# A hybrid-mixer and mixture-of-experts layer on one core: six residual row passes move, in halves, from before the experts to the ends of experts 1 to 12

## The chip, the cores and the metric

The kernel runs on one core of one Trainium2 chip. The metric is the device time of one execution in microseconds (us), lower is better; each version is timed in several executions and the median is given. One more execution is profiled, and all rows of a trace come from it.

## The reference

One layer of a diffusion backbone works on 128 context tokens and 256 latent tokens (384 in all, 1024 features). Cut to what matters here:

```python
def _layer(x, mod, init, ...):
    sh1, sc1, g1, sh2, sc2, g2 = jnp.split(mod, 6, axis=-1)
    y, finals = _mixer(x * (1 + sc1) + sh1, init, ...)          # three scan mixers, one output projection
    x = _layer_norm(ALPHA * x + g1 * y, ln1_g, ln1_b)           # first norm
    f = _moe(x * (1 + sc2) + sh2, w_router, b_router, w_gate, w_up, w_down)
    return _layer_norm(ALPHA * x + g2 * f, ln2_g, ln2_b)        # second norm

def _moe(h, ...):                                                # 16 experts, grouped top-2, D_FF = 512
    ...                                                          # routing: softmax, best group, best two, weights
    act = silu(h @ w_gate[e]) * (h @ w_up[e]) * combine[e]
    return sum over e of act @ w_down[e]
```

The residual `ALPHA * x` of the second norm needs the first norm's output in full: `ALPHA * ((x - mean) * rstd * ln1_g + ln1_b)` on all 384 rows. Nothing in the routing or in the experts reads it.

## The kernel before

The 384 rows are three row tiles `i` = 0, 1, 2 of 128 partitions x 1024 columns, kept in `X1`. Each engine runs its own list of instructions, written out by hand; semaphores order them. `step(...)` on VectorE issues an instruction and waits for its own completion; `lo`, `gated` and `tokens_lo` don't wait.

**Output projection, first norm, router (per row tile).** TensorE projects one half of a row tile at a time (`project_last(i, half)`), turns the mixed rows (`turned_rows`: eight transposes and sixteen small matmuls for the router's logits). VectorE mixes a half with the input (`mixed_half`: a product, an addition, statistics), then makes the normalized and modulated rows `H2` (`centred_rows`, `scaled_rows`) and the router's scores (`router_logits`, `selection`). ScalarE takes the square root of the variance, copies the turned rows out of PSUM and takes the exponentials. TensorE's order is: halves (0,0), (0,1), (1,0), turned rows 0, (1,1), (2,0), turned rows 1, (2,1), turned rows 2.

**The residual rows.** For each row tile two passes over 1024 columns in place in `X1`: `centred`, which subtracts the mean and multiplies with the gain `ln1_g`, and `residual`, which multiplies with `ALPHA * rstd` and adds the bias `ALPHA * ln1_b`. Before the change, row tile 0 gets both passes and row tile 1 its first between `selection` and `mixed_half(i, 1)`; the other three stand just before expert 0.

**Routing.** VectorE ranks the experts and makes two selection matrices; TensorE gathers the tokens of experts 0 and 1 with them (`selected`, 96 matmuls); GpSimd scatters all rows to `slot_rows` in HBM, from which the later experts read theirs.

**Experts 0 to 15.** Every weight unit of 128x1024 is split in a high part (ScalarE, `hi`) and a low part (VectorE, `lo`), and TensorE makes three products from them. An expert has twelve units: gate 0 to 3 (of which each expert does its successor's), up 4 to 7, then next gate 8 and 9, down 10 to 13, next gate 14 and 15. High and low parts have four buffers each, so `hi` of a unit waits for TensorE's use of the unit four before. SyncE's queue loads the weights two experts ahead into two sets of slots (`ring`, `ring2`), each piece when `lo` has read the old one. VectorE's experts 2 to 13 are a loop of six turns of two experts (L2348). After expert 0 stand six small instructions of `picks`.

**Norm parameters.** `ln_b` holds four rows: `ln1_g`, `ln1_b`, `ln2_g`, `ln2_b`, each broadcast to 128 partitions. GpSimd's queue loads the last two right after the scatter, and the gains `g2_b` behind them. The last expert's slots (`last_sel`, `last_T`, `pick_diag`) lie over the first two.

**End.** Picked expert rows are mixed with the residual and the second norm is made per row tile (`mixed_rows`, `result`).

Of the kernel before, what the change touches and what calls it, by code (L numbers as in the profile page):

```python
# [29 lines left out]
ALU = mybir.AluOpType  # L30
# [3 lines left out]
P = 128  # L34
D = 1024
KD = D // P
G = 512
# [4 lines left out]
NT = T // P  # L42
SPANS = [(0, SEQ), (SEQ, T)]
H = 4
NE = 16
NG = 4
NPAIR = NE // 2
D_IN = 11 * G + 16
GATE_OFF = 11 * G
ALPHA = 2.0 ** 0.25  # L50
# [35 lines left out]
    "dve wout_used sco_top sco_full hg_start hg_scores hg_taken hg_fwd hg_bwd hg_final kb_T kb_T_sb s_fin s_fin_sb o_ready o_sq o_sum o_rstd o_T yh_done "  # L86
    "o_norm f_abs f_ln m_rows c_T c_cols bc_ready p_exp p_mask zeroed_first kT_ready ke_ready "
    "kT_sb cfin_ready cfin_sb w_ready si_ready qs_ready num_ready ml_scores floor_cols n0_ready h_done h_var h_rstd hn_ready hn_T ym_done "
    "mod2_ready mod_stored g_in yr_done yh_full t_taken y_ready ln_var ln_std h2_ready h2_T h2_T_sb logits_ready "
    "smax_ready sexp_ready mask_ready ranks_ready route_ready "  # L90
    "sg_ready act_ready act_T act_T_sb out_sb hi_ready lo_dve unit_used h_lo hg_hi hg_lo act_lo zero_tile in_zeroed dispatched xg_T "
    "picked_scaled out_tile g2_in g1_in x_ready slot_sel router_sums last_sel last_sel_T last_sel_sb reloaded pick_diag "
# [172 lines left out]
def build(nc, a, outs):  # L265
    with ExitStack() as ctx:
# [3 lines left out]
        S = {n: ctx.enter_context(nc.semaphore(n)) for n in SEMS}  # L270
# [12 lines left out]
        base = (nc.sbuf_base + 31) // 32 * 32  # L283
# [130 lines left out]
        def moe(off, n):  # L414
            return arena[:, off:off + n]

        X1 = moe(0, 3072).rearrange("p (i d) -> p i d", i=NT)
# [2 lines left out]
        g1_b = place("gain1_rows", o_conv + PIECE, 2048).rearrange("p (s d) -> p s d", s=2)  # L420
        sc2_b = [place("scale2_first", o_conv + PIECE + 2048, 1024), moe(8192, 1024)]
        sh2_b = [place("shift2_first", o_conv + PIECE + 3072, 1024), moe(3072, 1024)]
        ln_b = moe(6144, 4096).rearrange("p (v d) -> p v d", v=4)
        g2_b = moe(10240, 2048).rearrange("p (s d) -> p s d", s=2)
        pos2 = moe(3072 + 1024, 2048).rearrange("p (i d) -> p i d", i=2)
        h2T = extra.rearrange("p (k t) -> p k t", k=KD)
# [49 lines left out]
        row_mean = kept[:, 46:49]  # L476
        row_sq = kept[:, 49:52]
        row_rstd = kept[:, 52:55]
        ln_rstd, ln_rstd_a = kept[:, 55:58], kept[:, 58:61]
        ln_mv = kept[:, 61:67].rearrange("p (i x) -> p i x", i=NT)  # L480
        pick_diag = moe(6800, 512).rearrange("p (c i t) -> p c i t", c=2, i=2)
        last_sel = moe(7312, 384).rearrange("p (i r) -> p i r", i=NT)
        last_T = moe(7696, 384).rearrange("p (i t) -> p i t", i=NT)
        iota = place("iota", o_hg + 5760, 128)
        tri = place("tri", o_hg + 5888, 128)
        desc16 = place("desc16", 16 * U + 912 + 6016, 16)
# [186 lines left out]
        def _(pool):  # L673
# [44 lines left out]
            for n in range(8):  # L718
                d = n % 2
                pool.wait_ge(S["p_exp"], 3 * n + 3)  # L720
                v = PW_[:, n % 2, :].rearrange("p (b t) -> p b t", t=P)
# [39 lines left out]
                    pool.indirect_dma_start(slot_rows, bass.IndirectOffsetOnAxis(row_i[:, NT * c + i:NT * c + i + 1], 0),  # L761
                                            H2[:, i, :], None).then_inc(S["dispatched"], 16)

            pool.wait_ge(S["out_S"], 16)
            for v, name in enumerate(("ln2_g", "ln2_b"), 2):
                pool.dma_start(ln_b[:, v, :], a[name][0].partition_broadcast(P)).then_inc(S["g2_in"], 16)
            pool.wait_ge(S["out_C"], 16)
            modulation([g2_b[:, s, :] for s in range(2)], 3, "g2_in")

            pool.wait_ge(S["pick_ready"], 1)  # L770
            over = pool.value_load(over_i[0:1, 0:1], min_val=0, max_val=T)
            for b in range(2):
# [983 lines left out]
        def _(dve):  # L1756
            done = {}

            def step(ins, name="dve"):

                done[name] = done.get(name, 0) + 1
                ins.then_inc(S[name], 1)
                dve.wait_ge(S[name], done[name])
# [5 lines left out]
            tt, ts, stt = dve.tensor_tensor, dve.tensor_scalar, dve.scalar_tensor_tensor  # L1769
# [18 lines left out]
            t = [tiny_tmp[:, 8 * n:8 * n + 8] for n in range(3)]  # L1788
# [56 lines left out]
            for job in JOBS:  # L1845
# [3 lines left out]
                elif kind == "xT" and job[1]:  # L1849
                    _, i, half = job  # L1850
# [304 lines left out]
            def mean(i):  # L2155
                return ln_mv[:, i, 0:1]
# [7 lines left out]
            def scaled_rows(i, last="dve"):  # L2164
                step(stt(H2[:, i, :], H2[:, i, :], ln_rstd[:, i:i + 1], sh2_b[min(i, 1)], ALU.mult, ALU.add), last)  # L2165
# [12 lines left out]
                step(dve.reciprocal(exp_inv[:, i:i + 1], exp_sum[:, i:i + 1]))  # L2178
                step(stt(sel[:, i, :], expd[:, i, :], exp_inv[:, i:i + 1], b_router, ALU.mult, ALU.add))

            def centred(i):

                step(ts(ln_rstd_a[:, i:i + 1], ln_rstd[:, i:i + 1], ALPHA, None, ALU.mult))
                step(stt(X1[:, i, :], X1[:, i, :], mean(i), gain, ALU.subtract, ALU.mult))  # L2184

            def residual(i):

                if i != 1:
                    centred(i)
                step(stt(X1[:, i, :], X1[:, i, :], ln_rstd_a[:, i:i + 1], bias, ALU.mult, ALU.add))  # L2190

            dve.wait_ge(S["g_in"], 16 * 6)
            for u in (6, 7):
# [12 lines left out]
            for i in range(1, NT):  # L2206
                mixed_half(i, 0)
                router_logits(i - 1)
                selection(i - 1)
                if i == 1:  # L2210
                    residual(0)
                else:
                    centred(1)
                mixed_half(i, 1)
                centred_rows(i)
                if i < NT - 1:
                    scaled_rows(i)
# [24 lines left out]
            for c in range(2):  # L2242
                step(ts(chosen[:, c], place_in, float(c), None, ALU.is_equal))

            scaled_rows(NT - 1, "h2_ready")

            def per_choice(x):
                return x.unsqueeze(1).broadcast_to([P, 2, NT, NE])
# [67 lines left out]
            def expert(n, b, bank=0):  # L2316

                up, down, gate = expert_slot(1, b), expert_slot(2, b), expert_slot(0, 1 - b)
                for q in range(4):
                    lo(n, 4 + q, up, q)  # L2320
                tokens_lo(n + 1, 1 - b, (0, 1), bank)
                for q in range(2):
                    lo(n, GATE_NEXT[q], gate, q)
                gated(n)
                lo(n, 10, down, 0)
                act_lo(n)
                for q in range(1, 4):
                    lo(n, 10 + q, down, q)
                for q in (2, 3):
                    lo(n, GATE_NEXT[q], gate, q)  # L2330

            def expert_pass(base):
                gate = expert_slot(0, 0)
                lo(base, 0, gate, 0)
                tokens_lo(base, 0, (0,))
                lo(base, 1, gate, 1)
                lo(base, 2, gate, 2)
                tokens_lo(base, 0, (1,))
                lo(base, 3, gate, 3)
                if base == 0:  # L2340
                    residual(1)
                    residual(2)
                    last_slots()
                expert(base, 0, 0 if base else 5)
                if base == 0:
                    picks()
                expert(base + 1, 1)
                with dve.Fori(1, NPAIR - 1) as i:  # L2348
                    for b in range(2):
                        expert(2 * i + (base + b), b)  # L2350
                expert(base + NE - 2, 0)
                n = base + NE - 1
                up, down = expert_slot(1, 1), expert_slot(2, 1)
                for q in range(4):
                    lo(n, 4 + q, up, q)
                gated(n)
                lo(n, 8, down, 0)
                act_lo(n)
                for q in range(1, 4):
                    lo(n, 8 + q, down, q)  # L2360
                return dve.value_load(over_i[0:1, 0:1], min_val=0, max_val=T) if base == 0 else None
# [24 lines left out]
            def result(i):  # L2386

                x = X1[:, i, :]
                dve.wait_ge(S["ln_std"], NT + 2 * i + 2)
                step(stt(x, x, row_mean[:, i:i + 1], ln_b[:, 2, :], ALU.add, ALU.mult))  # L2390
                step(dve.reciprocal(row_rstd[:, i:i + 1], row_rstd[:, i:i + 1]))
                step(stt(x, x, row_rstd[:, i:i + 1], ln_b[:, 3, :], ALU.mult, ALU.add), "out_tile")

            mixed_rows(0)
            mixed_rows(1)
# [55 lines left out]
```

## Time and profile before

| | us |
|---|---|
| median of 3 runs | 732.19 (731.52 to 733.46) |
| the profiled execution | 731.01 |
| its span (first to last instruction) | 729.3 |
| from the first residual-row instruction to the end of the experts, about | 368 to 697 |

The sum of a change is made against the profiled execution (731.01 us, of which 1.71 us lie around the span) and then set beside the median. In a row of a group, "x" counts instructions; "busy" is time in which the engine worked; what stands in brackets is the engine's idle time just before and what ended it.

### The profile page before, as it was taken

Reading aid. Unit: us, or ns where it says so; the run is one execution under the profiler, and the core shown is the slowest. Engines: PE = TensorE matmul, PEld = TensorE weight load, DVE = VectorE, ACT = ScalarE, POOL = GpSimd, SP = SyncE. Lnnn points to the kernel's source line nnn. Section 1 sums busy time; section 2 is a strip of 40 time slices with the busy share of each in tenths; the row PEclk is TensorE's granted clock in tenths of the full one; section 3 lists DMA queues with packets and bytes.
Section 4 is the critical chain, followed back from the end, with each engine's and each line's share of the span. In section 5 each row is a group of like instructions: output and inputs, shape, how many; then the busy total and the mean of one; then the engine's idle time right before and its main releaser. Section 6 shows DMA issues by size and latency. Waiting matters only on the chain.

```text
span 729.3 us, 12727 instructions
## 1 busy us (share of the span) xinstructions
PE 676.2 (93%) x4906; PEld 560.1 (77%) x4906; DVE 579.7 (79%) x844; ACT 441.6 (61%) x612; POOL 56.9 (8%) x88
## 2 busy tenths in 40 slices
PE   4699999999899999999979999999999999999881
PEld 2487998898688989956868788888888888888640
DVE  2739998798994367678488998999999999999765
ACT  1537867363232455693134689888888888888731
POOL 2060000000011010122002300000000000000310
PEclk9799999999999999999989999999999999999996
DMA  9999496645767699949916999999999999999432
GB/s 322 357 253 330 174 360 228 221 145 196 274 244 243 208 391 377 342 162 294 285 32 274 337 398 399 399 400 399 401 399 400 399 400 399 400 399 400 167 128 86
DMA packets 91324, 219.17 MB, mean 301 GB/s; under 512 B 3339, under 2 KB 3635, under 8 KB 91271
## 3 DMA queue, kind: packets, MB, share of 16 engines
q1 hardware_dynamic: 84928, 199.24, 74.3%
q0 software_dynamic: 5840, 18.94, 8.0%
q8 instruction: 34, 0.56, 0.3%
q10 hardware_dynamic: 503, 0.28, 0.1%
q14 instruction: 19, 0.16, 0.1%
HBM read 179.08 MB, written 39.36 MB: 300 GB/s over the span
## 4 chain that ended last, share of the span: by engine, by line
PE 73%; DVE 18%; ACT 3%; DMA 3%; issue 2%; SPq 1%; DVEq 0%; ACTq 0%
PE ps L1214 70%; DMA ring<-in_w_in 3%; PE ps L1654 2%; DVE w_lo L1817 2%; DVE arena L1977 1%; DVE arena L1976 1%; PE ps L1673 1%; DVE arena L1922 1%; DVE w_lo L2296 1%; ACT w_hi L843 1%; SPq L562 1%; DVE arena L2184 1%; DVE arena L2165 1%; DVE arena L2390 1%; DVE arena L2160 1%
## 5 line engine op out<-in xcount | busy, mean ns | idle before, releaser
L2296 DVE TENSOR_TENSOR w_lo<-ring,w_hi 128x1024 fp32r<-128x1024 f32 x96 | 114.7, 1220 | 8.9 <-ACT w_hi L1098 7.9
L2296 DVE TENSOR_TENSOR w_lo<-arena,w_hi 128x1024 fp32r<-128x1024 f32 x96 | 114.6, 1220 | 8.6 <-ACT w_hi L1098 7.1
L1098 ACT ACTIVATE w_hi<-ring 128x1024 fp32r<-128x1024 f32 x96 | 100.6, 1062 | 19.7 <-PE ps L1214 19.3
L1098 ACT ACTIVATE w_hi<-arena 128x1024 fp32r<-128x1024 f32 x96 | 101.1, 1064 | 14.9 <-PE ps L1214 14.7
L1214 PE MATMUL ps<-h_hi,w_lo 128*128 128x384 f32 x288 | 101.4, 352 | 8.6 <-DVE w_lo L1817 6.9
L1214 PE MATMUL ps<-w_hi,slot_tokens_lo 128*128 128x512 f32 x256 | 102.7, 401 | 1.2 <-DVE w_lo L2296 1.1
L1214 PE MATMUL ps<-w_hi,slot_tokens_hi 128*128 128x512 f32 x256 | 100.2, 391 | 0.0
L1214 PE MATMUL ps<-w_lo,slot_tokens_hi 128*128 128x512 f32 x256 | 99.8, 390 | 0.0
L1214 PE MATMUL ps<-h_hi,w_hi 128*128 128x384 f32 x288 | 97.2, 338 | 0.0
L1214 PE MATMUL ps<-h_lo,w_hi 128*128 128x384 f32 x288 | 97.1, 337 | 0.0
L1817 DVE TENSOR_TENSOR w_lo<-ring,w_hi 128x1024 fp32r<-128x1024 f32 x44 | 53.6, 1225 | 23.9 <-ACT w_hi L843 22.9
L843 ACT ACTIVATE w_hi<-ring 128x1024 fp32r<-128x1024 f32 x44 | 46.1, 1052 | 32.4 <-PE ps L1214 29.9
L1214 PEld LDWEIGHTS ps<-h_hi,w_lo 128*128 128x128 f32 x288 | 54.5, 189 | 13.4 <-issue 10.2
L1214 PE MATMUL ps<-arena 128*32 128x32 f32 (+5 forms) x1528 | 55.2, 219 | 2.9 <-DVE arena L2068 1.4
L1214 PEld LDWEIGHTS ps<-w_hi,slot_tokens_lo 128*128 128x128 f32 x256 | 48.1, 188 | 11.0 <-DVE w_lo L2296 1.5
L1214 PEld LDWEIGHTS ps<-w_hi,slot_tokens_hi 128*128 128x128 f32 x256 | 48.0, 188 | 10.4
L924 ACT ACTIVATE arena<-ps,small 128x384 f32<-128x384 f32 x32 | 18.5, 580 | 61.5 <-PE ps L1214 61.4
L1214 PEld LDWEIGHTS ps<-w_lo,slot_tokens_hi 128*128 128x128 f32 x256 | 48.2, 188 | 9.2
L1214 PEld LDWEIGHTS ps<-h_lo,w_hi 128*128 128x128 f32 x288 | 54.7, 190 | 0.5
L1214 PEld LDWEIGHTS ps<-h_hi,w_hi 128*128 128x128 f32 x288 | 54.6, 190 | 0.0
L1214 PE MATMUL ps<-w_hi,expert_act_lo 128*128 128x512 f32 x128 | 51.7, 404 | 2.7 <-DVE expert_act_lo L2314 1.4
L1214 PEld LDWEIGHTS ps<-arena 128*32 128x32 f32 (+3 forms) x1528 | 43.8, 121 | 11.9 <-issue 4.1
(393 smaller groups left out, 1166.9 us busy)
## 6 DMA issues: line engine op xcount, KB each, us to landing
slot_rows<-arena SPq DMA_DIRECT2D x12, 2048.0 KB, 17.9
ring<-in_w_in SPq DMA_DIRECT2D x11, 2048.0 KB, 10.3
ring<-in_w_ada SPq DMA_DIRECT2D x10, 2048.0 KB, 9.2
ring<-in_w_gate SPq DMA_DIRECT2D x8, 2048.0 KB, 18.3
ring<-in_w_up SPq DMA_DIRECT2D x8, 2048.0 KB, 20.6
arena<-in_w_up SPq DMA_DIRECT2D x8, 2048.0 KB, 20.6
ring<-in_w_down SPq DMA_DIRECT2D x8, 2048.0 KB, 15.2
arena<-in_w_gate SPq DMA_DIRECT2D x8, 2048.0 KB, 18.2
```

The costliest lines, as they stand in the source:

```text
L562: sp.dma_start(x_in[:, 0, :], a["x_prompt"][0]).then_inc(S["x_in"], 16)
L843: act.activation(part_unit(w_hi, u % 4, col), raw_unit(p % NSLOT, u % 4, col), ACT.Copy).then_inc(S["hi_ready"], 1)
L924: act.activation(chunk(dst_of[g], c), bank[:, 0:T], ACT.Gelu_apprx_tanh if g == "rg" else ACT.Identity, bias=bias).then_inc(S["z_taken"], 1)
L1098: act.activation(w_hi[:, at_ % 4, :], raw[:, q * QUARTER:(q + 1) * QUARTER], ACT.Copy).then_inc(S["hi_ready"], 1)
L1214: return pe.matmul(out, lhsT, rhs, start=start, stop=stop, skip_group_check=open_)
L1654: last = pe.transpose(ps[:, half, k * P:(k + 1) * P], XG[b][:, (4 * half + k) * P:(4 * half + k + 1) * P], ident)
L1673: last = pe.transpose(ps[:, 2, k * P:(k + 1) * P], AC[:, k * P:(k + 1) * P], ident)
L1817: tt(lo, raw, hi.bitcast(F32), ALU.subtract).then_inc(S["lo_dve"], 1)
L1922: step(dve.tensor_tensor_scan(hv, av, uv, init, ALU.mult, ALU.add))
L1976: step(tt(qh[right_q], qh[right_q], first.broadcast_to(shape), ALU.mult))
L1977: step(tt(kh[1 - right_q], kh[1 - right_q], last.broadcast_to(shape), ALU.mult))
L2296: tt(w_lo[:, at_ % 4, :], raw[:, q * QUARTER:(q + 1) * QUARTER], w_hi[:, at_ % 4, :].bitcast(F32), ALU.subtract).then_inc(S["lo_dve"], 1)
```

## The change

All six residual passes leave their places before the experts. Each is cut in two halves of 512 columns, and VectorE does one of the twelve halves at the end of each of experts 1 to 12; experts 1 to 13 of the first pass over the experts are therefore written out and no loop on VectorE. As the first norm's gain and bias are now in use until expert 12, the second norm's parameter rows are loaded over them, by GpSimd's queue after all six passes (`rows_normed`), and `last_sel`, `last_T` and `pick_diag` move to where the second norm's rows lay before.

```diff
-        ln_b = moe(6144, 4096).rearrange("p (v d) -> p v d", v=4)
+        ln_b = moe(6144, 2048).rearrange("p (v d) -> p v d", v=2)
...
-        pick_diag = moe(6800, 512).rearrange("p (c i t) -> p c i t", c=2, i=2)
-        last_sel = moe(7312, 384).rearrange("p (i r) -> p i r", i=NT)
-        last_T = moe(7696, 384).rearrange("p (i t) -> p i t", i=NT)
+        pick_diag = moe(8192, 512).rearrange("p (c i t) -> p c i t", c=2, i=2)
+        last_sel = moe(8704, 384).rearrange("p (i r) -> p i r", i=NT)
+        last_T = moe(9088, 384).rearrange("p (i t) -> p i t", i=NT)
...
-            pool.wait_ge(S["out_S"], 16)
-            for v, name in enumerate(("ln2_g", "ln2_b"), 2):
-                pool.dma_start(ln_b[:, v, :], a[name][0].partition_broadcast(P)).then_inc(S["g2_in"], 16)
             pool.wait_ge(S["out_C"], 16)
             modulation([g2_b[:, s, :] for s in range(2)], 3, "g2_in")
 
+            pool.wait_ge(S["rows_normed"], 2 * NT)
+            for v, name in enumerate(("ln2_g", "ln2_b")):
+                pool.dma_start(ln_b[:, v, :], a[name][0].partition_broadcast(P)).then_inc(S["g2_in"], 16)
             pool.wait_ge(S["pick_ready"], 1)
...
-            def centred(i):
-
-                step(ts(ln_rstd_a[:, i:i + 1], ln_rstd[:, i:i + 1], ALPHA, None, ALU.mult))
-                step(stt(X1[:, i, :], X1[:, i, :], mean(i), gain, ALU.subtract, ALU.mult))
-
-            def residual(i):
-
-                if i != 1:
-                    centred(i)
-                step(stt(X1[:, i, :], X1[:, i, :], ln_rstd_a[:, i:i + 1], bias, ALU.mult, ALU.add))
+            def centred(i, half):
+
+                cols = slice(half * G, (half + 1) * G)
+                if half == 0:
+                    step(ts(ln_rstd_a[:, i:i + 1], ln_rstd[:, i:i + 1], ALPHA, None, ALU.mult))
+                step(stt(X1[:, i, cols], X1[:, i, cols], mean(i), gain[:, cols], ALU.subtract, ALU.mult))
+
+            def residual(i, half):
+
+                cols = slice(half * G, (half + 1) * G)
+                step(stt(X1[:, i, cols], X1[:, i, cols], ln_rstd_a[:, i:i + 1], bias[:, cols], ALU.mult, ALU.add), "rows_normed")
...
                 selection(i - 1)
-                if i == 1:
-                    residual(0)
-                else:
-                    centred(1)
                 mixed_half(i, 1)
...
                 if base == 0:
-                    residual(1)
-                    residual(2)
                     last_slots()
                 expert(base, 0, 0 if base else 5)
                 if base == 0:
                     picks()
-                expert(base + 1, 1)
-                with dve.Fori(1, NPAIR - 1) as i:
-                    for b in range(2):
-                        expert(2 * i + (base + b), b)
+                    for i in range(NT):
+                        for e, (part, half) in enumerate(((centred, 0), (centred, 1), (residual, 0), (residual, 1)), 4 * i + 1):
+                            expert(e, e % 2)
+                            part(i, half)
+                    expert(NE - 3, 1)
+                else:
+                    expert(base + 1, 1)
+                    with dve.Fori(1, NPAIR - 1) as i:
+                        for b in range(2):
+                            expert(2 * i + (base + b), b)
                 expert(base + NE - 2, 0)
...
-                step(stt(x, x, row_mean[:, i:i + 1], ln_b[:, 2, :], ALU.add, ALU.mult))
+                step(stt(x, x, row_mean[:, i:i + 1], ln_b[:, 0, :], ALU.add, ALU.mult))
...
-                step(stt(x, x, row_rstd[:, i:i + 1], ln_b[:, 3, :], ALU.mult, ALU.add), "out_tile")
+                step(stt(x, x, row_rstd[:, i:i + 1], ln_b[:, 1, :], ALU.mult, ALU.add), "out_tile")
```

The other lines rename a semaphore's increment (`h2_ready`, which nothing waits for, goes; `rows_normed` comes).

## Rows read from the trace of the kernel before

**Rows 1.** The page: the chain that ended last, by engine.
```profile
PE 73%; DVE 18%; ACT 3%; DMA 3%; issue 2%; SPq 1%; DVEq 0%; ACTq 0%
```

**Rows 2.** That chain in order of time: start us, us, engine, tile, line.
```profile
367.99 1.30 DVE arena L2184
...
420.35 8.52 PE ps L1214 x36
...
438.77 8.51 PE ps L1214 x36
...
456.92 8.50 PE ps L1214 x36
```

**Rows 3.** VectorE's timeline around the removed passes: start us, us, instruction.
```profile
356.07 0.69 DVE L2150 SCALAR_TENSOR_TENSOR arena<-arena 128x512 f32<-128x512 f32 x1
...
367.80 0.15 DVE L2183 TENSOR_SCALAR small<-small 128x1 f32<-128x1 f32 x1
...
370.63 0.69 DVE L2149 TENSOR_TENSOR arena<-ps,gain_rows 128x512 f32<-128x512 f32 x1
...
381.41 0.69 DVE L2149 TENSOR_TENSOR arena<-ps,gain_rows 128x512 f32<-128x512 f32 x1
...
404.25 1.28 DVE L2190 SCALAR_TENSOR_TENSOR arena<-arena,small 128x1024 f32<-128x1024 f32 x1
...
408.39 1.11 DVE L2283 TENSOR_SCALAR arena<-iota,small 128x128 f32<-128x128 f32 x3
```

**Rows 4.** TensorE's timeline, from the projection to expert 0.
```profile
367.74 0.63 PE L1214 MATMUL ps<-w_out_lo,ym_hi 128*128 128x512 f32 x1
...
371.09 0.60 PE L1584 MATMUL ps<-small,arena 128*128 128x128 f32 x4
...
373.89 2.31 PE L1214 MATMUL ps<-router_w,extra 128*128 128x16 f32 x16 [1.13 <-ACT extra L1049]
...
380.15 0.60 PE L1584 MATMUL ps<-small,arena 128*128 128x128 f32 x4
...
393.24 10.98 PE L1214 MATMUL ps<-slot_sel,arena 128*128 128x128 f32 x96 [1.12 <-DVE slot_sel L2257]
...
410.82 0.50 PE L1214 MATMUL ps<-w_hi,slot_tokens_lo 128*128 128x512 f32 x1 [1.12 <-DVE w_lo L2296]
...
416.64 0.47 PE L1214 MATMUL ps<-w_hi,slot_tokens_lo 128*128 128x512 f32 x1
```

**Rows 5.** ScalarE's timeline, router and expert 0.
```profile
383.57 0.60 ACT L1049 ACTIVATE extra<-ps 128x512 f32<-128x512 f32 x1 [0.67 <-PE ps L1584]
...
411.24 1.05 ACT L1098 ACTIVATE w_hi<-ring 128x1024 fp32r<-128x1024 f32 x1
```

**Rows 6.** A stretch of 1 us: TensorE's busy time, granted clock, DMA share, GB/s.
```profile
377.00:378.00 1.00, 1.00 (x4) 0.50 0.00 0
```

**Rows 7.** One expert's stretch: PE, PEld, DVE, ACT, POOL busy; clock; DMA share; GB/s.
```profile
658.00:676.15 18.15, 18.13 (x86) 14.69 (x85) 16.54 (x17) 15.21 (x18) 0.00 (x0) 1.00 1.04 400
```

**Rows 8.** VectorE's timeline: the end of expert 0, and that of expert 12.
```profile
425.89 0.16 DVE L2286 TENSOR_SCALAR small<-small 128x6 f32<-128x6 f32 x1
...
427.09 2.36 DVE L2296 TENSOR_TENSOR w_lo<-arena,w_hi 128x1024 fp32r<-128x1024 f32 x2
...
642.72 2.43 DVE L2296 TENSOR_TENSOR w_lo<-arena,w_hi 128x1024 fp32r<-128x1024 f32 x2
```

**Rows 9.** TensorE's timeline: the first up product of expert 13.
```profile
647.53 0.48 PE L1214 MATMUL ps<-w_hi,slot_tokens_lo 128*128 128x512 f32 x1
```

**Rows 10.** SyncE's queue: the issue of expert 15's gate piece.
```profile
648.49 0.41 SPq L589 DMA_DIRECT2D arena<-in_w_gate  x1
```

**Rows 11.** DMA issues: KB each, us to landing: that piece, and GpSimd's load of `ln2_g`.
```profile
arena<-in_w_gate SPq DMA_DIRECT2D x1, 2048.0 KB, 18.0
...
arena<-in_ln_g POOLq DMA_DIRECT2D x1, 512.0 KB, 6.3
```

**Rows 12.** ScalarE's timeline: the first use of that piece.
```profile
667.48 1.07 ACT L1098 ACTIVATE w_hi<-arena 128x1024 fp32r<-128x1024 f32 x1
```

More of the change, by code:

```diff
@@ L88 @@
     "kT_sb cfin_ready cfin_sb w_ready si_ready qs_ready num_ready ml_scores floor_cols n0_ready h_done h_var h_rstd hn_ready hn_T ym_done "
-    "mod2_ready mod_stored g_in yr_done yh_full t_taken y_ready ln_var ln_std h2_ready h2_T h2_T_sb logits_ready "
+    "mod2_ready mod_stored g_in yr_done yh_full t_taken y_ready ln_var ln_std rows_normed h2_T h2_T_sb logits_ready "
     "smax_ready sexp_ready mask_ready ranks_ready route_ready "
@@ L2243, in _ @@
                 step(ts(chosen[:, c], place_in, float(c), None, ALU.is_equal))
-            scaled_rows(NT - 1, "h2_ready")
+            scaled_rows(NT - 1)
             def per_choice(x):
```

## The prediction

> **What bounds the kernel now.** First the page's chain that ended last: TensorE has 73% of it, VectorE 18% [rows 1]. In order of time the chain shows where these 18% lie: before the experts it runs through VectorE, the first residual passes among it, while from expert 1 on it is TensorE alone, 18.15 us from one expert's down products to the next's [rows 2]. A stretch of that length shows TensorE busy for all of it at the full clock, VectorE busy for 16.54 us, and the DMA engines with no time left, at 400 GB/s [rows 7]. So there are three places to cost: the router's stretch, where VectorE leads; the start of expert 0; and the steady experts, where VectorE has 1.6 us to spare for each expert and the weights' stream has none.
>
> **Router's stretch: what is removed.** Between 367.80 and 370.63 VectorE does row tile 0's scalar and two passes, 2.83 us; at 379.90 it does tile 1's scalar and first pass, ending before 381.41, 1.51 us [rows 3]. Together 4.34 us leave VectorE's list. I follow what is late next. VectorE reaches the second half of tile 1 at 367.80, but its projection's last product ends at 367.74 + 0.63 = 368.37 [rows 4]; with a tenth for the semaphore it starts at about 368.5, 2.15 us earlier than 370.63. TensorE's order is fixed: half (2,0) until 371.09, then turned rows 1 [rows 4]. Their second four transposes no longer wait for VectorE. ScalarE's two copies (0.60 each, as in [rows 5]) then follow the transposes from 371.7 on, and the sixteen router products can start at about 372.4, not at 373.89 [rows 4]. They also end nearer to their start, since their last part ran at the half clock; I take half (2,1) to start 1.7 us earlier, and to end 1.7 us earlier than 380.15. VectorE would be free for that half at 381.41 - 2.15 - 1.51 = 377.75, but the projection is there only at about 378.7: of its 3.66 us it keeps 2.7. The next in line is ScalarE: its copy of the last turned half starts at 383.57 after an idle 0.67 us [rows 5]. All that it does before is ordered behind half (2,1), so it can come earlier by 1.7 + 0.67 = 2.4 us and no more. From there routing is one line of VectorE and TensorE work, to the gather at 393.24, which starts when VectorE's selection matrix is there [rows 4]. So the stretch gives **2.4 us**.
>
> Its bounds: 3.7 us at the top, all of VectorE's 3.66, if half (2,1) ran at the full clock. Its twelve products took some 4.1 us, of which a microsecond is seen at 0.50 of the clock, the 1.2 GHz level [rows 4, 6]. At the bottom 1.2 us, if the half clock comes to lie on the last eight of tile 2's router products: sixteen take 2.31 us [rows 4], so eight at double time cost 1.2 us more.
>
> **Start of expert 0.** Row tile 1's second pass and tile 2's scalar and two passes leave, 404.25 to 408.39, 4.14 us; `last_slots` (1.11 us) stays [rows 3]. TensorE is in the gather and the gate products then, and waits only 1.12 us for the first up unit at 410.82 [rows 4]: that is the upper bound. What is late next is ScalarE: its high part of up unit 7 starts at 411.24 and ends at 412.29, and its time follows the gate products, not the removed passes [rows 5]. Behind it VectorE still has the low part of unit 7 (1.22, half of the pair in [rows 8]), two token halves (half as wide, about 0.6 each) and the low part of gate unit 8: about 415.95, against TensorE's 416.64 there [rows 4]. I take **0.7 us**; the other 0.4 turn into a wait at unit 8.
>
> **Ends of experts 1 to 12: what is added.** A pass of this form over 512 columns takes 0.69 us and the next instruction starts 0.73 us after it [rows 3]. Twelve of them and three scalars of 0.19 us make 9.3 us, against 2.83 + 1.51 + 4.14 = 8.5 us before. An expert gets at most 0.92 us, less than VectorE's spare 1.6 [rows 7]. What stands behind the half is the next expert's up unit 4. VectorE has done that at 642.72 + 2.43 = 645.15, and TensorE uses it at 647.53 [rows 8, 9]: 2.4 us of cover, and VectorE catches up by unit 7, where it waits for ScalarE anyway. SyncE's queue waits for VectorE's unit 7 before it issues the up piece, so it is not later. The kernel shows such a case already: `picks` holds VectorE from 425.89 to 427.09, 1.20 us at the same place after expert 0 [rows 8], and expert 1's down products still start 18.4 us after expert 0's, with three more transposes for `last_sel` between them, against 18.15 us for the next [rows 2]. I cost the twelve halves at **nothing**; without the cover it is 0.9 us an expert at most. That the loop is written out I cost at nothing too: its branches go from VectorE, for which TensorE does not wait there.
>
> **The parameter rows.** Two loads of 512 KB, 1.05 MB, move from the head of the weights' stream to the end of expert 12. At 400 GB/s they are 2.6 us of DMA time [rows 7], in a stream that has no gaps. GpSimd's wait for `rows_normed` holds up only what it does after the last experts, and the rows are used after that. The piece to watch is expert 15's gate: issued at 648.49, landed 18.0 us later at 666.5, first used at 667.48 [rows 10, 11, 12], which is 1.0 us to spare; Its high part ends at 668.55 and its low part at 669.8 or a little later (1.22 us, VectorE's list in front of it), while TensorE, which has 24 up products to do from about 647.53 + 18.15 on [rows 2, 9] at 8.51 / 36 us each, wants it at 671.3. I call that another 1.0 us, so 2.0 us of lateness cost nothing. The same 1.05 MB stood ahead of this piece before too (they landed 6.3 us after their issue [rows 11]), and the stream starts with the scatter, 2.4 us earlier, while TensorE starts 3.1 us earlier: 0.7 us of the 2.0 goes. If the early loads had lain wholly in idle DMA time, the piece would be 0.7 + 2.6 - 2.0 = 1.3 us too late for TensorE. I take **nothing**, and 1.3 us as the other end. The Trainium skill, "DMA: Bandwidth & Descriptors", section "Queues, rings and completion order", speaks against the change here: each DMA engine takes turns between the queues that have work, packet by packet, so GpSimd's loads would not wait behind SyncE's backlog but push it back. No row here shows the two queues side by side late in the experts; by that rule alone the sum would be 1.8 us, not 3.1.
>
> **The sum.** 2.4 + 0.7 + 0 + 0 = 3.1 us off the profiled 731.01 us gives 727.9; that execution lay 1.18 us under the median, so I expect a median of 732.19 - 3.1 = **729.1 us**. `last_sel` and its neighbours move only in address.
>
> **Rivals.**
> - *The clock falls better*: half (2,1) at the full level, 3.7 + 0.7 = 4.4 us, 727.8. For it: the products before it are closer together. Against: the half clock came after the router's small products [rows 4, 6], and these stay.
> - *The clock falls worse*: the half level on tile 2's router products, 1.2 + 0.7 = 1.9 us, 730.3. For it: the small products come 2.4 us earlier, and the low stretch need not.
> - *GpSimd's loads delay the gate pieces of experts 14 and 15*: 3.1 - 1.3 = 1.8 us, 730.4. For it: DMA share 1.04 [rows 7]; against: the same bytes leave the head.
> - *The early passes were hidden anyway* and the change does not do what it says: only expert 0's 0.7 us, 731.5. Against: the chain runs through them [rows 2].
> - *Slower: VectorE's halves reach TensorE.* If VectorE is more than 2.4 us late at unit 4 it holds TensorE at every expert's start; the whole 9.3 us added, less 3.1, gives 738.4. Against: `picks` [rows 8]. It decides only if the halves take three times their row, or if VectorE does not catch up within the expert.
>
> **How the numbers follow.** My forecast has 0.50, between 728.2 and 730.0 by itself. Better clock 0.10, worse clock 0.16, loads 0.10, hidden anyway 0.07, slower 0.07. A measurement of this kernel can tell about 0.3%, 2.2 us. Faster by more: the forecast, the better clock and a little of the worse clock and the loads, 0.63. Slower by more: 0.07. The same: 0.30. The range from 727.6 to 731.5 leaves out the slow case, part of "hidden anyway" and the best corner (3.7 + 1.1 us).
>
> **What the profile will show.** Right: VectorE waits for TensorE before the second halves of tiles 1 and 2; the gather starts near 390.8 instead of 393.24; TensorE's first up product near 407.3 with no VectorE wait before it; experts still 18.15 us apart; VectorE busy 17.2 to 17.5 us in an expert. Wrong: the gather earlier by less than 1.5 us (the clock), TensorE waiting for VectorE at an up unit (halves not covered), or ScalarE waiting for a DMA at a gate unit of expert 13 or 14 (loads).

## The result, and the profile after

The median of seven executions is 728.29 us (723.59 to 730.86), beside 732.26 us of the kernel before in the same comparison (seven, 731.52 to 734.80): a ratio of 0.993, 95% interval 0.9908 to 0.9953, about 5 us by the ratio (the two medians lie 4.0 us apart). The forecast was 3.1 us.

The profiled execution took 723.59 us (span 721.9), 7.4 us less than that of before; it is the fastest of the seven. In the chain that ended last [rows 1], VectorE's share fell from 18% to 15%. Three per cent of the span are some 20 us, more than the 8.5 us of passes that moved, so the shares alone don't say where the gain lies; the stages do.

```profile
PE 75%; DVE 15%; ACT 3%; DMA 3%; issue 2%; SPq 1%; DVEq 0%; ACTq 0%
```

**The router's stretch.** VectorE's timeline at the second halves of row tiles 1 and 2 [rows 3], with no idle time in brackets:

```profile
367.80 0.69 DVE L2149 TENSOR_TENSOR arena<-ps,gain_rows 128x512 f32<-128x512 f32 x1
...
377.06 0.69 DVE L2149 TENSOR_TENSOR arena<-ps,gain_rows 128x512 f32<-128x512 f32 x1
```

TensorE's timeline, the last products of these two halves [rows 4]:

```profile
366.50 0.39 PE L1214 MATMUL ps<-w_out_lo,ym_hi 128*128 128x512 f32 x1
...
375.48 0.40 PE L1214 MATMUL ps<-w_out_lo,ym_hi 128*128 128x512 f32 x1
```

Two stretches of the kernel after (busy TensorE, granted clock, DMA share, GB/s):

```profile
365.00:368.00 3.00, 3.00 (x15) 1.00 0.20 71
...
376.00:379.00 3.00, 0.78 (x7) 1.00 0.60 153
```

and the same of the kernel before:

```profile
365.00:368.00 3.00, 3.00 (x9) 0.52 0.15 57
376.00:379.00 3.00, 3.00 (x9) 0.54 0.00 0
```

VectorE does not wait for TensorE at either half. The half that I took as ready at 368.37 was ready at 366.50 + 0.39 = 366.89, since its products ran at 2.4 GHz here and had run partly at 1.2 GHz, the low level, before. Up to 367.80 us both kernels give VectorE and TensorE the same work, so that this half came earlier is the execution's doing and not the change's. VectorE starts the second half of tile 2 at 377.06 instead of 381.41, 4.35 us earlier: all that was removed from its list there.

**The start of expert 0.** The chain in order of time [rows 2]:

```profile
388.89 15.12 PE ps L1214 x114
...
404.03 1.06 ACT w_hi L1098
...
405.11 1.28 ACT L1109
...
406.90 1.06 ACT w_hi L1098
...
407.98 1.23 DVE w_lo L2293
409.21 1.20 DVE slot_tokens_lo L2300 x2
410.41 1.14 DVE w_lo L2293
...
415.40 4.64 PE ps L1214 x19
```

The gather starts at 388.89 instead of 393.24 [rows 4], and expert 0's down products follow it after 26.51 us instead of 420.35 - 393.24 = 27.11. In front of them stands ScalarE now: its 1.28 us step at 405.11 stands between two high parts, and VectorE's low parts follow ScalarE's.

**The experts.** VectorE's timeline at the end of expert 1, with the first of the twelve halves, and one expert's stretch from down products to down products (PE, PEld, DVE, ACT, POOL busy; clock; DMA share; GB/s) [rows 7, 8]:

```profile
438.23 1.22 DVE L2293 TENSOR_TENSOR w_lo<-ring,w_hi 128x1024 fp32r<-128x1024 f32 x1
439.37 0.15 DVE L2185 TENSOR_SCALAR small<-small 128x1 f32<-128x1 f32 x1
439.55 0.75 DVE L2186 SCALAR_TENSOR_TENSOR arena<-arena,small 128x512 f32<-128x512 f32 x1
440.56 2.36 DVE L2293 TENSOR_TENSOR w_lo<-ring,w_hi 128x1024 fp32r<-128x1024 f32 x2 [0.26 <-ACT w_hi L1098]
```

```profile
433.56:451.72 18.16, 18.14 (x86) 14.66 (x84) 17.18 (x19) 16.49 (x24) 0.00 (x0) 1.00 1.04 399
```

A half costs VectorE 0.75 us, and here it waits for ScalarE right behind it. TensorE is busy for the whole of the 18.16 us. From expert 0's to expert 13's down products there are 651.46 - 415.40 = 236.06 us; the kernel before takes 236.18.

**The parameter rows.** The timelines of SyncE's queue (the slot rows, expert 15's gate piece) and of GpSimd (its two loads), the landings (KB each, us from issue to landing) and ScalarE's first use of that piece [rows 10 to 12]:

```profile
638.01 3.45 SPq L594 DMA_DIRECT2D arena<-slot_rows  x1
...
639.86 0.53 POOL L769 DMA_DIRECT2D arena<-in_ln_g  x1 [237.88 <-DVE arena L2191]
640.38 0.53 POOL L769 DMA_DIRECT2D arena<-in_ln_b  x1
...
641.74 1.59 SPq L589 DMA_DIRECT2D arena<-in_w_gate  x1
```

```profile
arena<-in_w_gate SPq DMA_DIRECT2D x1, 2048.0 KB, 20.2
...
arena<-slot_rows SPq DMA_DIRECT2D x1, 512.0 KB, 18.5
arena<-in_ln_g POOLq DMA_DIRECT2D x1, 512.0 KB, 7.1
arena<-in_ln_b POOLq DMA_DIRECT2D x1, 512.0 KB, 9.1
```

```profile
662.41 1.07 ACT L1098 ACTIVATE w_hi<-arena 128x1024 fp32r<-128x1024 f32 x1
```

The gate piece lands at about 661.9 and is used at 662.41: about 0.4 us to spare, where the kernel before had 1.0. It is not late. SyncE's slot rows, issued 1.85 us before `ln2_g`, land at 656.5, and `ln2_g` at 647.0: the loads don't stand behind SyncE's backlog. The Trainium skill, "DMA: Bandwidth & Descriptors", section "Queues, rings and completion order", says that each DMA engine takes turns between the queues with work; these landings agree.

**The end** is where the two profiled executions differ by more than the change. The chain from the last expert's output to the mixing of the picked rows:

```profile
692.21 1.09 ACT expert_out L1129 x2
693.31 0.55 issue
693.86 7.12 PE ps L1214 x16
```

and in the kernel before:

```profile
697.32 1.09 ACT expert_out L1129 x2
698.41 1.20 issue
699.61 8.80 PE ps L1214 x16
```

There `expert_out` started 5.11 us later, the issue gap was longer, and the granted clock was 0.60 between 699 and 702, against 1.00 here. These 2.3 us are the execution's, not the change's. In the other traces the same sixteen products take 7.12 us (again, expert0_only, silu_early, five_loads, late_after, late_before) or 8.82 us (before_again, no_halves, router_only, whole_rows), with the removed passes in place or not. So 4.35 + 0.60 + 0.12 = 5.07 us are left for the change.

### The profile page after: what moved, and what is told of

The parts are those of the page before. It is cut to its first block, busy times and chain, and to the rows that moved or that the text cites. A ratio compares the mean times of both kernels' runs of the same rounds, so it can differ in the third digit from the quotient of the medians.

```text
span 721.9 us, 12564 instructions
## 1 busy us (share of the span) xinstructions
PE 672.7 (93%) x4906; PEld 557.4 (77%) x4906; DVE 578.5 (80%) x850; ACT 441.6 (61%) x612; POOL 57.0 (8%) x88
## 4 chain that ended last, share of the span: by engine, by line
PE 75%; DVE 15%; ACT 3%; DMA 3%; issue 2%; SPq 1%; DVEq 0%; ACTq 0%
PE ps L1214 71%; DMA ring<-in_w_in 3%; PE ps L1654 2%; DVE w_lo L1817 2%; DVE arena L1977 1%; DVE arena L1976 1%; PE ps L1673 1%; DVE arena L1922 1%; ACT w_hi L843 1%; SPq L562 1%; DVE arena L2165 1%; DVE arena L2391 1%; DVE arena L2160 1%; DVE arena L2393 1%; DVE ln_stats L2151 0%
## 5 line engine op out<-in xcount | busy, mean ns | idle before, releaser
L1214 PEld LDWEIGHTS ps<-w_hi,slot_tokens_hi 128*128 128x128 f32 x256 | 48.0, 188 | 10.3
```

Of the source, the lines that this page charges most:

```text
L1214: return pe.matmul(out, lhsT, rhs, start=start, stop=stop, skip_group_check=open_)
```

## The experiments

**The kernel after once more (again).** No edit.

> The changed kernel once more, to see its executions as a set. Theory 1 (the clock decides what the router's stretch gives back): the removed 4.3 us of VectorE count in full where no half-clock stretch lies on the second halves of row tiles 1 and 2, and 2.4 us or less where one does; the executions then spread over 3 us or more, the profile's gather starts between 388.9 and 391 us, and it starts early where the granted clock over 363 to 380 us is full. Theory 2 (the first profiled execution, 723.59 us, was chance, and the gain is the 3.1 us of the prediction): the median lies 3 us under the kernel before, at 729, and the gather at 390.8 us with half-clock stretches as before.

Measured: median 727.40 us, ratio 0.9926 (0.9905 to 0.9947), profiled 723.76. Again there is no low level between 363 and 380 and the gather starts at 389.02, 26.51 us before expert 0's down products. The executions spread over 5.6 us, as Theory 1 has it.

**Without the halves (no_halves).** The six residual passes are left out altogether; GpSimd's loads wait for the end of expert 12 by another semaphore.

```diff
-            pool.wait_ge(S["rows_normed"], 2 * NT)
+            pool.wait_ge(S["lo_dve"], MIX_DVE + 12 * 12 + 16)
...
-                            part(i, half)
```

> The changed kernel without its twelve half passes (the residual rows are left out of the computation); GpSimd's loads wait for the end of expert 12 instead. Theory (halves are covered): TensorE's experts stay 18.15 us apart and the time is that of the changed kernel within its spread, 728 us. Rival (halves hold TensorE or delay the weights): up to 9 us faster, 719 us.

Measured: median 727.33 us, ratio 0.9919 (0.9891 to 0.9947), not to be told from the kernel after. In the expert for which the kernel after has 17.18 us of VectorE above, there are 16.45 here, and the expert takes 18.16 us all the same. From expert 0's to expert 13's down products there are 651.34 - 415.24 = 236.10 us, against 236.06 with the halves. The halves cost nothing.

**Low clock filled up (fill_after, fill_before).** Identity products on TensorE: 4 behind each turned row tile's transposes, 12 before the last four transposes, 14 before the last mixing; in the kernel after and in the kernel before.

```diff
+            def fill(products, bank):
+
+                for _ in range(products):
+                    mm(ps[:, bank, 0:P], ident, ident)
...
+                    if i == NT - 1 and half:
+                        fill(12, 1)
...
+                fill(4, 1)
...
+            fill(14, 2)
```

> The changed kernel with small products of the identity on TensorE where it waits in the router's stretch (4 after each turned row tile, 12 before the last second half) and 14 before the last mixing; their results go to a PSUM bank that nothing reads. Theory 1: if TensorE's low clock follows its sparse stretches, the half level leaves the stretch from 363 to 380 us and the first microseconds of the mixing, the gather starts near 388.9 us in the profile, and the median falls to 724 to 726 us with a spread under 2 us. Theory 2: the extra products change nothing or cost their own 0.4 us a row tile, 728 to 730 us.

> The kernel before with the same added products. Theory 1: in the router's stretch VectorE leads whatever the clock is (it reaches the second half of tile 1 at 370.6 us, after the projection's end at 368.4), so there the clock gives nothing; only the last mixing can gain, at most the 1.7 us between sixteen products at 8.8 and at 7.1 us; median 730 to 732 us. Theory 2: the same as before, 732 us.

Measured: 732.60 us, 0.9999 (0.9982 to 1.0017), and 736.74 us, 1.0043 (1.0022 to 1.0063). Both became some 4 to 5 us slower, more than either theory allowed, so the theory behind the fill fell. The chain of the first, at the gather, and the stretch in which it starts:

```profile
391.36 17.64 PE ps L1214 x114
```

```profile
389.00:392.00 3.00, 2.10 (x14) 0.65 0.32 111
```

In the profiled execution the low level left the stretch from 363 to 380, but it did not go: it moved onto the gather and the eighteen gate products that the chain counts with it, which take 17.64 us instead of 15.12. The gather also starts 1.5 us later, 28.18 us after VectorE's last step on row tile 0's `H2` instead of 26.63. At the end, the fourteen products stand behind the issue gap, and lengthen the mixing from 7.1 us to 10.3.

**Expert 0's part alone (expert0_only).** The kernel after with the early three passes back in the router's stretch, whole.

```diff
                 selection(i - 1)
+                if i == 1:
+                    step(ts(ln_rstd_a[:, 0:1], ln_rstd[:, 0:1], ALPHA, None, ALU.mult))
+                    step(stt(X1[:, 0, :], X1[:, 0, :], mean(0), gain, ALU.subtract, ALU.mult))
+                    step(stt(X1[:, 0, :], X1[:, 0, :], ln_rstd_a[:, 0:1], bias, ALU.mult, ALU.add), "rows_normed")
+                else:
+                    step(ts(ln_rstd_a[:, 1:2], ln_rstd[:, 1:2], ALPHA, None, ALU.mult))
+                    step(stt(X1[:, 1, :], X1[:, 1, :], mean(1), gain, ALU.subtract, ALU.mult))
                 mixed_half(i, 1)
```

> Only the part before expert 0 is changed: row tile 0's two passes and tile 1's first stay in the router's stretch, the other three passes go in six halves to the ends of experts 1 to 6. Theory (the router's stretch gives 4.3 us, expert 0's start 0.6): the gather starts at 393.2 us as before the change, expert 0's down products come 0.6 us after that point earlier than before, and the median is 0.6 us under the kernel before, about 731.9. Rival (most of the gain lies in expert 0 or in the experts themselves): 729 us or less.

Measured: 732.37 us, 0.999 (0.9974 to 1.0006): 0.7 us, inside the spread. Its trace shows 423.29 - 396.78 = 26.51 us from the gather to the down products, so the 0.60 us come from this part. The gather itself came at 396.78, not at the 393.2 expected: VectorE waited for the second half of row tile 2, whose products ran at 0.50 of the clock, as all of TensorE's work did from 374 to 383.

```profile
384.03 0.69 DVE L2149 TENSOR_TENSOR arena<-ps,gain_rows 128x512 f32<-128x512 f32 x1 [1.52 <-PE ps L1214]
```

**The router's part alone (router_only).** Its complement: 4.34 us of passes stand before expert 0, the rest in six halves.

```diff
                 if base == 0:
+                    step(ts(ln_rstd_a[:, 1:2], ln_rstd[:, 1:2], ALPHA, None, ALU.mult))
+                    step(stt(X1[:, 1, :], X1[:, 1, :], mean(1), gain, ALU.subtract, ALU.mult))
+                    step(ts(ln_rstd_a[:, 2:3], ln_rstd[:, 2:3], ALPHA, None, ALU.mult))
+                    step(stt(X1[:, 2, :], X1[:, 2, :], mean(2), gain, ALU.subtract, ALU.mult))
+                    step(stt(X1[:, 2, :], X1[:, 2, :], ln_rstd_a[:, 2:3], bias, ALU.mult, ALU.add), "rows_normed")
                     last_slots()
```

> The kernel after, but 4.34 us of residual passes still stand before expert 0 (row tile 1's scalar and first pass, row tile 2's scalar and two passes, whole); only what stood in the router's stretch is left out there, and it is done in six halves at the ends of experts 1 to 6. Mine now: the stretch alone gives 4.3 us where its halves run at the full clock (gather at 388.9 or 389.0), the gather is 27.1 us from expert 0's down products as in the kernel before, and the median is 0.6 us above the kernel after, 728.6 to 728.9, some 4 us under the kernel before. My term on record: 2.4 us, gather at 390.8, median 730. Rival, the two parts overlap (VectorE, earlier in the router, would be ready at expert 0 anyway): no difference from the kernel after, gather to down products 26.5.

Measured: 728.04 us, 0.9944 (0.9925 to 0.9963), 4.1 us with 2.7 to 5.5: the router's stretch gives nearly all of the gain, and more than the 2.4 us of my sum. In its profiled execution the second half of tile 2 ran partly at the low level, and so did the start of the gather, which came at 389.93 and not at 388.9 or 389.0:

```profile
373.00:377.00 4.00, 4.00 (x13) 0.57 0.00 0
387.00:394.00 7.00, 7.00 (x36) 0.51 0.53 201
```

From the start of the gather to the down products it took 28.34 us, not the 27.1 expected. From the end of the gather and these gate products to the down products it took 418.27 - 406.88 = 11.39 us, as in the kernel after (415.40 - 404.01). The slow gather hid VectorE's passes, so this trace can't tell whether the two parts add up; the medians (4.1 + 0.7) don't contradict it.

**The kernel before once more (before_again).**

> The kernel before once more, for a second trace of its router's stretch. If the low clock only falls where it falls by the execution, the gather starts between 393 and 397 (393.24 in the first trace), VectorE still reaches the second half of row tile 1 after its passes, 2.8 us after its scores, and the distance from gather to expert 0's down products is 27.11 us again.

Measured: 735.62 us in the one execution. The gather starts at 397.71, a little outside the range; 2.84 us of that lie before the stretch. VectorE reaches the second half of tile 1 after the same 8.36 us (from its last step on row tile 0's `H2`), but waits for the second half of tile 2:

```profile
384.84 0.69 DVE L2149 TENSOR_TENSOR arena<-ps,gain_rows 128x512 f32<-128x512 f32 x1 [0.63 <-PE ps L1214]
```

27.12 us lie between the gather and the down products, as expected.

**TensorE late (late_after, late_before).** Identity products before the second halves of tiles 1 and 2, in either kernel.

```diff
+                if i:
+                    late(14)
                 project_last(i, 1)
```

> The kernel after with 14 extra identity products (1.55 us at the full clock) on TensorE before the second half of row tile 1 and again before that of row tile 2. Mine: TensorE is only some 0.8 us ahead of VectorE at the first and 1.1 us at the second, so VectorE waits there, starts the first half some 0.75 and the second some 2.0 us later, and the gather starts 2.0 us later, 390.9 (where the stretch has the full clock). Rival, TensorE has the 2 us of lead that it had in the kernel before: nothing.

> The kernel before with the same two times 14 extra identity products. Mine: VectorE is still at row tile 0's passes when the first delayed half is ready, so it starts that half at 370.6 as without them, and the second half between nothing and 1.1 us later than 381.4; the gather starts 0 to 1.1 us later than without. Rival, TensorE sets this stretch before as well: 1.55 us later at the first half, 3 us at the gather.

Measured: 732.36 us, 1.0003 (0.9985 to 1.0021), and 732.17 us, 0.9998 (0.9985 to 1.0011). I had mis-sized the edit: a product here is two instructions, and the fourteen took 3.1 us at the full clock. VectorE's timeline in the kernel after with it:

```profile
370.75 0.69 DVE L2156 TENSOR_TENSOR arena<-ps,gain_rows 128x512 f32<-128x512 f32 x1 [2.36 <-PE ps L1214]
...
382.57 0.69 DVE L2156 TENSOR_TENSOR arena<-ps,gain_rows 128x512 f32<-128x512 f32 x1 [2.59 <-PE ps L1214]
```

and in the kernel before:

```profile
373.26 0.69 DVE L2156 TENSOR_TENSOR arena<-ps,gain_rows 128x512 f32<-128x512 f32 x1 [1.18 <-PE ps L1214]
...
385.08 0.69 DVE L2156 TENSOR_TENSOR arena<-ps,gain_rows 128x512 f32<-128x512 f32 x1 [1.07 <-PE ps L1214]
```

In the kernel after, the first wait is 3.1 us less the 0.8 us by which TensorE was ahead (367.80 against 367.0). In the kernel before, I expected no wait at the first half; there the fourteen products took 5.0 us, since the low level lay on them in this execution. The same edit cost the kernel after 4 to 5 us of median and the kernel before nothing that can be told. In the traces the gather still comes 1.2 us earlier after row tile 0's `H2` with the change (32.19 us) than without (33.36). With TensorE late the medians show no gain from the change: the gain lasts as long as TensorE is ahead of VectorE in this stretch.

**Whole passes (whole_rows).** A scalar and both passes of a row tile, 2.83 us, at the end of each of experts 1 to 3.

```diff
-                            part(i, half)
+                        if e <= NT:
+                            i = e - 1
+                            step(ts(ln_rstd_a[:, i:i + 1], ln_rstd[:, i:i + 1], ALPHA, None, ALU.mult))
+                            step(stt(X1[:, i, :], X1[:, i, :], mean(i), gain, ALU.subtract, ALU.mult))
+                            step(stt(X1[:, i, :], X1[:, i, :], ln_rstd_a[:, i:i + 1], bias, ALU.mult, ALU.add), "rows_normed")
```

> The changed kernel, but each row tile's scalar and two passes stand whole, 2.83 us, at the ends of experts 1, 2 and 3. Theory (VectorE may be 2.4 us late at the next expert's up unit 4 before TensorE waits): TensorE waits about 0.4 us there in experts 2, 3 and 4, shown as a wait for the low part, and the median is about 1.3 us above the changed kernel's. Rival (any work up to VectorE's spare 1.6 us an expert is free, more is paid in full): 1.2 us an expert, 3.7 us in all. Second rival (the whole list of VectorE has slack): nothing.

Measured: 731.24 us, 0.9976 (0.9962 to 0.9989). That is 3 to 4 us above the kernel after. Expert 0's to expert 13's down products: 656.80 - 417.53 = 239.27 us, 3.2 us more than in the kernel after, 1.07 for each expert with passes. My theory had 0.4, the first rival 1.2. Its chain goes through VectorE:

```profile
441.65 1.29 DVE arena L2347
...
442.97 1.30 DVE arena L2348
...
444.29 4.63 DVE w_lo L2293 x4
448.93 1.20 DVE slot_tokens_lo L2300 x2
...
452.31 0.69 DVE arena L2307
```

So an expert took 2.83 - 1.07 = 1.76 us of passes at no cost. That is VectorE's spare in an expert (1.6 us by [rows 7]) and little else.

**More loads (five_loads).** Three further loads at the same place whose data nothing uses, 2.49 MB instead of 1.05.

```diff
+            modulation([g2_b[:, s, :] for s in range(2)], 3, "g2_in")
+            pool.dma_start(moe(9472, 768), a["ln2_g"][0][0:768].partition_broadcast(P)).then_inc(S["g2_in"], 16)
```

> The changed kernel with three more loads by GpSimd's queue behind the second norm's two rows at the end of expert 12: the two gain rows once more and 768 columns of a norm row into unused space, 1.44 MB, so 2.49 MB instead of 1.05. Theory (the bytes push the weights' stream back at 400 GB/s): expert 15's gate piece, which in the changed kernel's trace lands 0.43 us before its first use, lands 3.6 us later, ScalarE waits 3.2 us for it, TensorE has about 1 us of cover, and the median is 2 us above the changed kernel's. Rival (GpSimd's queue only takes bandwidth that the stream leaves): nothing. Second rival (the queues take turns and the loads cost more than their bytes): over 4 us.

Measured: 731.73 us, 0.9974 (0.9961 to 0.9988), 3 to 4 us above the kernel after. The chain:

```profile
646.88 22.85 DMA arena<-in_w_gate
...
669.75 1.07 ACT w_hi L1101
...
670.85 1.24 DVE w_lo L2296
...
672.22 1.64 PE ps L1217 x6
...
676.71 13.97 PE ps L1217 x60
```

ScalarE waits 3.25 us for expert 15's gate piece, and VectorE and TensorE wait in turn. Expert 14's down products start at 676.71, 257.30 us after expert 0's (419.41), instead of 669.53 - 415.40 = 254.13: 3.2 us late, nearly all of what ScalarE waits.

**ScalarE's step earlier (silu_early).** A Silu of one column on ScalarE behind its high part of the first tokens, so that the 1.28 us step ahead of expert 0's activation comes while ScalarE waits.

```diff
+                if base == 0:
+                    act.activation(rstd, eps, ACT.Silu)
```

> The changed kernel with a one-column Silu on ScalarE right after the first token copies, so that the table is loaded (1.28 us in the trace, between the high parts of up units 6 and 7) while ScalarE waits for TensorE. Theory (in expert 0 ScalarE, not VectorE, is what the other 0.5 us of the first up unit's 1.12 us went to): no TensorE wait before gate unit 8, expert 0's down products 0.5 us earlier relative to the gather, the median 0.5 us under the changed kernel's. Rival (VectorE's list still sets that point): the same time.

Measured: 728.00 us, 0.9917 (0.99 to 0.9935), between the kernel after's two medians, 727.40 and 728.29, and with an interval that overlaps theirs. Its chain shows no wait in front of the units any more:

```profile
393.44 25.50 PE ps L1216 x150
```

but the low level lay on the gather in this execution. That ScalarE's step stood in the way is shown; that removing it gains time is not.

## Why the prediction came out as it did

**Right in mechanism, too small in one term.** The gain came from where the prediction put it, VectorE's list in the router's stretch and at expert 0, and the experts and the loads took nothing of it. The term that was mis-sized is the router's stretch: 2.4 us, with 3.7 at the top, where the profile has 4.35 and the part alone 4.1 in the median. The waits of VectorE that were to be seen before the second halves of tiles 1 and 2 are not there in the profile.

**The step that failed** is "but its projection's last product ends at 367.74 + 0.63 = 368.37", and the like for half (2,1), "ends 1.7 us earlier". Both carry the ends of TensorE's halves over from one execution. They were set by low-clock stretches of that execution (0.52 of the clock between 365 and 368, 0.54 between 376 and 379), which [rows 6] show in part and which I used for a bound of half (2,1) alone. At the full clock both halves are ready before VectorE, and neither TensorE's order nor ScalarE's 0.67 us [rows 5] comes in between: its copy of the last turned half starts at 379.22 instead of 383.57, 4.35 us earlier too. The bound of 3.7 us was too low for the same reason: it kept the 368.37. Where the low level does lie on the halves, VectorE waits as forecast, as silu_early and five_loads show below.

**The size depends on the execution.** Time from VectorE's last step on row tile 0's `H2` (362.27 before, 362.26 after) to the gather, and its waits for TensorE at the second halves, in the profiled executions with no other edit in this stretch (an asterisk marks silu_early, with one instruction more on ScalarE behind it):

| passes in the router's stretch | us | waits |
|---|---|---|
| before | 30.97 | none |
| before_again | 32.60 | 0.63 |
| expert0_only | 33.39 | 1.52 |
| **passes away** | | |
| after, again, no_halves | 26.63, 26.64, 26.64 | none |
| router_only | 27.41 | 0.53 |
| whole_rows | 27.96 | none |
| silu_early* | 28.64 | 0.83, 1.04 |
| five_loads | 29.38 | 0.74, 1.15 |

The shortest of each group differ by 4.3 us, the means over the executions by 4.7 (32.3 and 27.6); with three and seven executions that differ by up to 2.8 us, the means say little more than "4 to 5". The kernel before loses to the low level too. The profile that I read was the shortest of its group, so the term was worked out from the best case of before and a poor case of after: 30.97 - 28.64 = 2.3 us is about my term, for an execution in which the halves run partly at the low level. Where the waits are, VectorE had to wait for such a half, as the forecast itself assumed. My "worse clock" rival is seen in whole_rows and five_loads, where tile 2's sixteen router products took 3.23 and 2.82 us instead of 1.92. The "better clock" rival (0.10) is what three of these seven executions did in full; that the first profile was one of them is luck.

**Expert 0** gave 0.60 us against 0.7, for the reason given: ScalarE is next, and TensorE waits 0.75 us at unit 8.

**The halves** cost nothing, as said, and VectorE's 17.18 us are at the lower edge of the 17.2 to 17.5 forecast. The cover was argued too large, though. At 2.83 us an expert is late by 1.07, so the limit lies at about 1.8 us and not at three times a half's row: VectorE's spare decides, not the 2.4 us by which it was ahead at unit 4.

**The loads** cost nothing, but with less in hand than I counted. ScalarE's slack for the gate pieces (from landing to first use) rose in the first experts: expert 2's piece landed at 409.83 + 19.5 and was used at 431.56 before, 2.2 us, and 404.80 + 17.3 and 426.62 after, 4.5 us. That fits the loads' having left the head of the stream, though no run moved the loads alone. The slack was 3.2 us at expert 14's and 0.4 at expert 15's, so the loads took 2.8 us there, close to the 2.6 of the forecast. What hid them was the slack gained at the head: the kernel before had 1.2 and 1.0 us at these two pieces. The "another 1.0 us" of TensorE's cover is not there: in five_loads a ScalarE that waited some 3.3 us made TensorE 3.2 us late.

**Open.** Whether the two parts add up exactly, and what makes the low level fall in one place in one execution and in another in the next: no run here settles that. How much of the spread over executions comes from this is not shown either.

## What to carry to other kernels

Before an end time on one engine is taken as what is late next, look at the granted clock under it, and work the term out at both levels: here the half level under one end time, carried along, turned 4.35 us into 2.4. For work added in turn after turn of a loop, an engine's spare time in a turn is what counts, and not its lead at one place. And a load moved into a saturated stream is paid for by the next piece's slack, so read that slack piece by piece, and ask what filled it up.

## What the runs showed of the hardware

From the output projection to the gather, TensorE's granted clock stood at 0.50, the 1.2 GHz level, for 3 to 10 us in a row, between 381 and 384 in three executions (after, again, no_halves) and at other places in the rest. The longest stretch was from 374 to 383 in expert0_only. It did so although TensorE counted as busy (7.00 of 7.00 us between 387 and 394 in router_only, at a mean of 0.51). Identity products put in between did not end it: the stretch of low clock moved, and where it met the gather and the gate products, they took 2.5 us more. In front of the last mixing TensorE waited for nothing that the profile shows, 0.55 us in the kernel after, 1.20 us in the kernel before and 1.61 us in no_halves.
